# Masks by a minimum after the exponential, slopes inside the banded product, value products three units behind

## The edit

- The triangle products and the SMASK products are gone, and with them IDENTB, TRI and SMASK.
- A new constant KEEP holds 3e38 where a key is kept and 0 where it is not. After the exponential, VectorE takes the minimum of PT and KEEP in place, for the diagonal units of group A and for every unit of group B.
- SWK and SWQ become one tile per key head with all 128 partitions: 64 rows of data, 4 rows of positions and slopes (loaded once), zeros elsewhere. The product over 128 rows gives the scores with the slope term. SWK holds two groups in turn.
- The bias additions that write SWK and SWQ are split in two, one half of the partitions on ScalarE and the other on VectorE.
- The rope projection WINR is read 128 columns wide instead of 64.
- LAG is 3 instead of 2, and there are four PT tiles instead of three; NQ is 9 instead of 10, NSQ 5 instead of 6. The search for the arena's places has another seed.

```diff
-    rnd = np.random.RandomState(1)
+    rnd = np.random.RandomState(3)
...
+        for kv in range(2):
+            a, v = region(f"SWK{kv}", [128, 1024], BF16, "sa012x3y")
...
+            a, v = region(f"SWQ{kv}", [128, 4, 4, 128], BF16, "sa012x3y")
...
-        for i in range(3):
+        for i in range(4):
             v, b = tile1(f"PT{i}", [128, 2, 512], BF16, "012x3y")
...
-        NQ = 10
+        NQ = 9
...
-        NSQ = 6
+        NSQ = 5
...
+        def winr2(k):
+
+            return WINR[:, k * 64:k * 64 + 128]
...
             def swq_after(c4):
                 def f(b):
-                    plus("act" if c4 % 2 == 0 or G == 0 else "dve", SWQ[:, :, c4, :],
-                         bk(b).rearrange("p (a b) -> p a b", a=4, b=128), 6 + c4, [bankb[b]], [bSWQ[c4]])
+                    for kv in range(2):
+                        r = (kv * 64, kv * 64 + 64)
+                        plus("dve" if kv else "act", SWQ[kv][r[0]:r[1], :, c4, :],
+                             bk(b, r).rearrange("p (a b) -> p a b", a=4, b=128), 6 + c4, r, [bankb[b]], [bSWQ[kv][c4]])
...
-            kr = it(group(rot, (64, 128), None, [(WINR[:, k, :], HT[:, k, :], [bWINR, bHT[k]]) for k in range(8)], rope_after))
+            kr = it(group(rot, None, None, [(winr2(k), HT[:, k, :], [bWINR, bHT[k]]) for k in range(8)], rope_after))
...
-        LAG = 2
+        LAG = 3
...
-                for (idx, c0, c1) in u.msk:
-                    b = u.pair[idx]
-                    S.op("pe", lambda h, b=b, c0=c0, c1=c1: h.matmul(bk(b, None, (c0, c1)), lhsT=IDENTB, rhs=TRI[:, 0:c1 - c0],
-                                                                     start=False, stop=True, skip_group_check=True),
-                         r=[bIDENT, bTRI], w=[bankb[b]])
...
-                    mm(b, None, None, SWK[r0:r1, tkt * 128:(tkt + 1) * 128], qv, True, False, [bSWK[tkt // 4]] + bSWQ)
-                    mm(b, None, None, IDENTB, SMASK[:, idx, kv, :], False, True, [bIDENT, bSM])
+                    mm(b, None, None, SWK[kv][:, tkt * 128:(tkt + 1) * 128], qv, True, True,
+                       [bSWK[kv][tkt // 4], bSWKa[kv], bSWQa[kv]] + bSWQ[kv])
...
+        def emit_keep(u):
+
+            p = u.pt
+            if u.kind == "mla":
+                if u.keep is None:
+                    return
+                n, c = u.keep
+                v = PT[p][:, 0:n, 0:c]
+                m = rap(KEEP_E0 + 128, [[256, n], [1, c]])
+            else:
+                i0 = 0 if u.n > 0 else 1
+                v = PT[p][:, i0:2, :].rearrange("p a (g q) -> p a g q", g=4, q=128)
+                m = rap(KEEP_E0 + i0 * 128, [[128, 2 - i0], [0, 4], [1, 128]])
+            S.op("dve", lambda h: h.tensor_tensor(out=v, in0=v, in1=m, op=ALU.min), r=[bPT[p], bKEEP], w=[bPT[p]])
...
             run_deferred()
             fill(c / 2)
+            if len(pending) > 1:
+                emit_keep(pending[-2])
             pending.append(u)
             if len(pending) > LAG:
                 emit_pv(pending.pop(0))
```

More of the change, by code:

```diff
@@ L270, in build_program @@
     win_d = din("win", [11 * 128, 1024])
-    winr_d = din("winr", [128, 512])
+    winr_d = din("winr", [128, 576])
     wqb_d = din("wqb", [128, 3072])
@@ L276, in build_program @@
     wdn_d = din("wdn", [4 * 128, 8192])
-    identf_d = din("identf", [128, 128])
     csx_d = din("csx", [128, T])
-    tri_d = din("tri", [128, 256])
-    smask_d = din("smask", [128, 2048])
+    keep_d = din("keep", [128, 640])
+    auxk_d = din("auxk", [4, 1024])
+    auxq_d = din("auxq", [8, 2048])
     out_d = nc.dram_tensor("out", [NG * 128, KC * 512], F32, kind="ExternalOutput").ap()
@@ L303, in tile1 @@
             return v, Buf(name, a)
-        IDENTB, bIDENT = tile1("identb", [128, 128], BF16, PH_ALL)
         ONESB, bONES = tile1("onesb", [128, 128], BF16, PH_ALL)
@@ L383, in build_program @@
             bVones.append(Buf(f"Vones{g}", a))
-        a_SWK, SWK = region("SWK", [128, T], BF16, "a012x3y")
-        bSWK = [Buf(f"SWK{g}", a_SWK) for g in range(NG)]
+        SWK, bSWK, bSWKa, SWQ, bSWQ, bSWQa, ZEROS = [], [], [], [], [], [], []
+        for kv in range(2):
+            a, v = region(f"SWK{kv}", [128, 1024], BF16, "sa012x3y")
+            SWK.append(v)
+            bSWK.append([Buf(f"SWK{kv}_{g}", a) for g in range(2)])
+            bSWKa.append(Buf(f"SWKa{kv}", a))
+            ZEROS.append((AR.ap(a, [128, 512], F32), bSWKa[kv], kv))
+            a, v = region(f"SWQ{kv}", [128, 4, 4, 128], BF16, "sa012x3y")
+            SWQ.append(v)
+            bSWQ.append([Buf(f"SWQ{kv}_{c}", a) for c in range(4)])
+            bSWQa.append(Buf(f"SWQa{kv}", a))
+            ZEROS.append((AR.ap(a, [128, 1024], F32), bSWQa[kv], kv))
         a_SWV = AR.alloc("SWV", 16 * 192 * 2, "sa012x3y")
@@ L389, in build_program @@
         SWV_E0 = a_SWV.lo // 2
[L390 to L393, removed]
+        a_KEEP, KEEP = region("KEEP", [128, 640], BF16, "sa012x3y")
+        bKEEP = Buf("KEEP", a_KEEP)
         ESK, bESK = tile1("ESK", [128, 512], F32, "sa012x3y")
         PT, bPT = [], []
-        for i in range(3):
+        for i in range(4):
             v, b = tile1(f"PT{i}", [128, 2, 512], BF16, "012x3y")
@@ L422, in build_program @@
             bWIN.append(b)
-        WINR, bWINR = tile1("WINR", [128, 8, 64], BF16, "sa012x")
+        a_WINR, WINR = region("WINR", [128, 576], BF16, "sa012x")
+        bWINR = Buf("WINR", a_WINR)
         WKV, bWKV = tile1("WKV", [128, 2, 1024], BF16, "sa012x")
@@ L590, in swa_streams, with plus @@
         def swa_streams(G, rot):
-            def plus(eng, out, in_, m, r, w):
+            def plus(eng, out, in_, m, rows, r, w):
+                bias = BCOL[rows[0]:rows[1], m:m + 1]
                 if eng == "act":
-                    S.op("act", lambda h: h.activation(out=out, in_=in_, func=AF.Identity, bias=BCOL[:, m:m + 1]), r=r + [bBCOL], w=w)
+                    S.op("act", lambda h: h.activation(out=out, in_=in_, func=AF.Identity, bias=bias), r=r + [bBCOL], w=w)
                 else:
-                    S.op("dve", lambda h: h.tensor_scalar(out=out, in0=in_, scalar1=BCOL[:, m:m + 1], scalar2=None, op0=ALU.add),
+                    S.op("dve", lambda h: h.tensor_scalar(out=out, in0=in_, scalar1=bias, scalar2=None, op0=ALU.add),
                          r=r + [bBCOL], w=w)
             def swk_after(b):
-                plus("act" if G == 0 else "dve", SWK[:, G * 512:(G + 1) * 512], bk(b), 5, [bankb[b]], [bSWK[G]])
+                for kv in range(2):
+                    r = (kv * 64, kv * 64 + 64)
+                    plus("dve" if kv else "act", SWK[kv][r[0]:r[1], G % 2 * 512:(G % 2 + 1) * 512], bk(b, r), 5, r, [bankb[b]], [bSWK[kv][G % 2]])
             def swq_after(c4):
                 def f(b):
-                    plus("act" if c4 % 2 == 0 or G == 0 else "dve", SWQ[:, :, c4, :],
-                         bk(b).rearrange("p (a b) -> p a b", a=4, b=128), 6 + c4, [bankb[b]], [bSWQ[c4]])
+                    for kv in range(2):
+                        r = (kv * 64, kv * 64 + 64)
+                        plus("dve" if kv else "act", SWQ[kv][r[0]:r[1], :, c4, :],
+                             bk(b, r).rearrange("p (a b) -> p a b", a=4, b=128), 6 + c4, r, [bankb[b]], [bSWQ[kv][c4]])
                 return f
@@ L780, in build_program @@
         S.op("dve", lambda h: h.memset(ONESB, 1.0), w=[bONES])
+        for v, b, kv in ZEROS:
+            S.op("dve", lambda h, v=v, kv=kv: h.memset(v[64 - 64 * kv:128 - 64 * kv, :], 0.0), w=[b])
         S.op("act", lambda h: h.activation(out=SILU, in_=CCOL, func=AF.Silu), r=[bCOLS], w=[bSILU])
@@ L799, in build_program @@
             win_dma(blk)
-        S.dma("pool", lambda h: h.dma_start(out=WINR.rearrange("p a b -> p (a b)"), in_=winr_d), bWINR, w=[bWINR])
+        S.dma("pool", lambda h: h.dma_start(out=WINR, in_=winr_d), bWINR, w=[bWINR])
         for i in range(4, 8):
@@ L805, in build_program @@
         S.dma("pool", lambda h: h.dma_start(out=WQB.rearrange("p a b -> p (a b)"), in_=wqb_d), bWQB, w=[bWQB])
-        S.dma("pool", lambda h: h.dma_start(out=IDENTB, in_=identf_d), bIDENT, w=[bIDENT])
-        S.dma("pool", lambda h: h.dma_start(out=TRI, in_=tri_d), bTRI, w=[bTRI])
+        S.dma("pool", lambda h: h.dma_start(out=KEEP, in_=keep_d), bKEEP, w=[bKEEP])
         for blk in (6, 7, 8, 9, 10):
             win_dma(blk)
-        S.dma("pool", lambda h: h.dma_start(out=SMASK.rearrange("p a b c -> p (a b c)"), in_=smask_d), bSM, w=[bSM])
+        for kv in range(2):
+            r0 = 64 - 64 * kv
+            S.dma("pool", lambda h, kv=kv, r0=r0: h.dma_start(out=SWK[kv][r0:r0 + 4, :], in_=auxk_d), bSWKa[kv], w=[bSWKa[kv]])
+            S.dma("pool", lambda h, kv=kv, r0=r0: h.dma_start(out=SWQ[kv][r0:r0 + 4, :, :, :].rearrange("p a b c -> p (a b c)"),
+                                                              in_=auxq_d[4 * kv:4 * kv + 4, :]), bSWQa[kv], w=[bSWQa[kv]])
```

(56 more changed lines are left out.)

## What the kernel has to compute

```python
# group A: 8 heads, 64 + 32 (rope) wide, dense causal
sc = (einsum(qn, k_nope) + einsum(qp, k_pe)) * scale
sc = where(kpos <= qpos, sc, -inf)
p  = softmax(sc);  out = p @ v
# group B: 8 query heads on 2 key heads, 64 wide, window 128, own + previous block of 128
sc = einsum(qb, kw) * 64 ** -0.5 - slopes * dist          # dist = t - s
sc = where((dist >= 0) & (dist < 128), sc, -inf)
p  = softmax(concat([sc, sink]))[..., :-1];  out = p @ vw
```

## The kernel as it stood

| | before |
|---|---|
| time, median of 3 runs | 948.97 us |
| the profiled execution's own time | 948.9 us |
| its span, slowest core | 947.4 us (cores 942.5 to 947.4) |
| PE busy | 857.4 us, 91%, 4421 matmuls |
| ACT busy | 501.2 us, 53% |
| DVE busy | 358.9 us, 38%, 562 instructions |
| POOL busy | 170.5 us, 18% |
| PE in the chain that ended last | 79% |

### Profiler output for the unedited kernel

The page is one execution under the profiler, slowest core; times in us unless marked ns, Lnnn a source line. Parts: engine busy times, 40 slices in busy tenths (PEclk is TensorE's granted clock), DMA queues, the critical chain, the costliest instruction groups (busy, mean ns, idle before and its releaser), DMA issues.

```text
span 947.4 us, 13047 instructions; the slowest of 8 cores (942.5 to 947.4 us)
## 1 busy us (share of the span) xinstructions
PE 857.4 (91%) x4421; PEld 385.7 (41%) x4421; DVE 358.9 (38%) x562; ACT 501.2 (53%) x741; POOL 170.5 (18%) x180
## 2 busy tenths in 40 slices
PE   1768879897999899999998999999999999999994
PEld 0324333433444344443443444444444444444441
DVE  1262765636453641224852122221112222111566
ACT  3055465557677878886887323234432323445543
POOL 6040212112111110245760000000000000003331
PEclk9969979989999999999999999999999999999997
DMA  8993323342311034204928005050043100000224
GB/s 183 170 173 97 101 45 56 77 95 51 57 23 23 1 89 90 90 1 167 166 54 148 1 1 89 1 90 1 15 76 55 34 1 1 1 1 1 90 89 178
DMA packets 13744, 63.50 MB, mean 67 GB/s; under 512 B 1776, under 2 KB 2032, under 8 KB 9968
## 3 DMA queue, kind: packets, MB, share of 16 engines
q0 software_dynamic: 8352, 36.41, 22.9%
q1 hardware_dynamic: 5328, 26.27, 7.9%
HBM read 90.69 MB, written 8.39 MB: 105 GB/s over the span
## 4 chain that ended last, share of the span: by engine, by line
PE 79%; ACT 7%; DVE 5%; DMA 4%; issue 4%; POOL 1%; DVEq 0%; ACTq 0%; POOLq 0%
PE ps L495 68%; PE ps L988 5%; PE ps L941 5%; DMA arena<-wada 4%; ACT arena L972 3%; DVE arena L1291 1%; PE ps L948 1%; ACT arena L1241 1%; DVE arena L550 1%; DVE arena L1024 1%; ACT arena L1004 1%; ACT arena L505 1%; ACT arena L499 1%; ACT arena L682 1%; DVE arena L1022 0%
## 5 line engine op out<-in xcount | busy, mean ns | idle before, releaser
L495 PE MATMUL ps<-arena 128*128 128x512 bf16 (+4 forms) x3685 | 765.1, 351 | 74.4 <-DMA arena<-wada 24.5
L495 PEld LDWEIGHTS ps<-arena 128*128 128x128 bf16 (+1 forms) x3685 | 322.5, 99 | 472.3 <-issue 150.5
L1273 DVE SCALAR_TENSOR_TENSOR arena<-ps,arena 128x512 f32<-128x512 f32 x128 | 95.7, 749 | 312.8 <-PE ps L495 312.8
L972 ACT ACTIVATE arena<-ps 128x1024 bf16<-128x1024 f32 x158 | 158.5, 1020 | 82.1 <-PE ps L495 44.0
L1260 ACT ACTIVATE arena<-ps 128x512 f32<-128x512 f32 x128 | 76.1, 595 | 210.0 <-PE ps L495 209.6
L641 POOL TENSOR_TENSOR arena<-arena 128x512 f32<-128x512 f32 (+2 forms) x49 | 65.2, 1331 | 183.4 <-ACT arena L1121 181.8
L941 PE MATMUL ps<-arena 128*128 128x512 bf16 (+1 forms) x320 | 87.6, 356 | 4.6 <-ACT arena L972 4.4
L1261 ACT ACTIVATE arena<-arena 128x512 bf16<-128x512 f32 x128 | 80.5, 629 | 11.9 <-ACT arena L1260 0.3
L988 PE MATMUL ps<-arena 128*128 128x512 bf16 (+1 forms) x320 | 85.6, 349 | 0.0
L980 POOL TENSOR_TENSOR arena<-arena 128x512 bf16<-128x512 f32 x32 | 41.3, 1292 | 191.5 <-ACT arena L979 171.7
L1121 ACT ACTIVATE arena<-arena 128x512 bf16<-128x512 f32 x56 | 35.3, 630 | 40.4 <-DVE arena L1273 35.8
(11 more groups left out here) (62 smaller groups left out, 337.2 us busy)
## 6 DMA issues: line engine op xcount, KB each, us to landing
arena<-wada POOLq DMA_DIRECT2D x24, 512.0 KB, 6.9
arena<-xt SPq DMA_DIRECT2D x8, 1024.0 KB, 8.9
arena<-xt SPq DMA_DIRECT2D x4, 2048.0 KB, 9.0
arena<-wup POOLq DMA_DIRECT2D x8, 1024.0 KB, 13.3
arena<-wdn POOLq DMA_DIRECT2D x8, 1024.0 KB, 18.9
out<-arena SPq DMA_DIRECT2D x12, 512.0 KB, 2.7
arena<-win POOLq DMA_DIRECT2D x11, 256.0 KB, 40.3
arena<-wo POOLq DMA_DIRECT2D x1, 2048.0 KB, 21.8
```

What stands on the lines that cost most here:

```text
L495: S.op("pe", lambda h: h.matmul(bk(bank, rows, cols), lhsT=lhsT, rhs=rhs, start=start, stop=stop), r=r, w=[bankb[bank]])
L972: S.op("act", lambda h: h.activation(out=PT[p][:, :, c0:c1], in_=PS[:, b0:b0 + 2, c0:c1], func=AF.Exp, scale=sc), r=[bankb[b0], bankb[b0 + ...
L1273: S.op("dve", lambda h, b=b, fb=fb: h.scalar_tensor_tensor(out=X1T[G][:, fb, :], in0=bk(b), scalar=MODCOL[:, 40 + fb:41 + fb], in1=X1T[G][ ...
```

## Expected

TensorE was taken to set the pace, busy 366.21 of 400 us between 100 and 500 us. Savings of 27, 7 and about 3 us made 37, of which 24 were taken as realised: 925 us, between 914 and 937.

## Measured

Run time stayed within half a per cent, down by 0.26%.

The changed kernel takes 0.9974 of the time before, 95% interval 0.9965 to 0.9984: 946.4 us against 948.9, a gain of 2.5 us where 24 were forecast. A median over all executions includes some in which one die was slowed, so the times in this text are the ratio of the undisturbed executions times 948.9 us.

The account below looks back on a forecast made before the run.

Parts of the forecast that it names:

- Together 37 us: Work leaving TensorE: 27 us from banded score and mask pairs, 7 us from triangles, about 3 us from the rope product.
- I take 24 of the 37 us as realised: About two thirds of TensorE's saving becomes gain; ScalarE, from 71% to about 77%, makes TensorE wait for some exponentials.
- That puts it near 277 of some 375 us, not the longest engine: VectorE's load, from 200.06 us between 100 and 500 us, gains 43 us, about 24 and about 10, yet is not longest.
- the danger: In the first group, VectorE busy 32.32 of 50 us, minima may delay evictions that free the filler's two banks; no price.
- The third unit of lag covers the minimum's own latency.: In the attention units, the longer lag was to hide the time each minimum takes; no size given.
- The way to the other side: Minima delay evictions and exponentials' consumers; TensorE's idle doubles, clock drops, 37 us return as waits: about 955 us; slower 0.03.

## Looking back

### Why the prediction was wrong

The forecast was 925 us, by 24 us; measured were 946.4, by 2.5.

**The main cause.** The masks' minima on VectorE, which the prediction took to lie off the path, cost 20.7 us. With all 96 of them left out and nothing else changed (but the slopes set to zero), the kernel took 925.7 us; with the same minima in the same places of VectorE's queue, but with no other engine waiting for what they write, it took 941.6. VectorE works through one queue in order, and its evictions free the PSUM banks that TensorE's next products write to. The change as a whole added 54 us to it (358.9 to 412.7 us busy), 41 of them by the minima, and TensorE's waits for VectorE went from 16.0 to 45.0 us; without the minima they were 26.0. TensorE's mean clock went from 0.970 to 0.959 on the cores shown, and was 0.965 without the minima.

**What was right.** "Together 37 us" leave TensorE: its busy time less what the clock cost (1 minus the mean clock, times the span, an estimate) went from 829.0 to 790.8 us, about 38. A banded score over 64 rows and its mask over 128 rows had started 0.33 us apart each, where two products of 128 rows start 0.215 us apart; putting the mask products back at full width, onto the same banks, cost 21 us of that work, where 62 x 0.215 and 32 x 0.215 make 20. In that kernel eight products in a row, scores and masks among them, took 1.89 us from 425.49 us on, which is seven steps of 0.215 and 0.38 for the last. So the longer step went with the alternation of 64 and 128 rows, and not with two products onto one bank. The Trainium skill, "TensorEngine Tiling (Array Packing)", "Key Properties", says that changing the tiling mode drains the engine; the trace before agrees, with 0.33 us for a step that otherwise takes 0.215.

**What came out by luck.** "I take 24 of the 37 us as realised" fits a kernel without the minima (925.7 us), but not for the reason given, that exponentials on ScalarE would be waited for. Without the minima TensorE waited 3.2 us longer for ScalarE than before (33.6 to 36.8) and 10.0 longer for VectorE (16.0 to 26.0): what was lost beside the minima was lost for the most part at VectorE too.

**The step that failed.** "That puts it near 277 of some 375 us, not the longest engine": VectorE's total was taken as what matters, and its gain of work has no term in the sum. The total was too high if anything (the minima are 50 us, not 67, since they were priced by an operation on f32 where they work on bf16, and VectorE was busy 249 of the 400 us from 100 to 500), and still the conclusion was wrong. A queue of 62% mean load, with evictions and minima in bursts, makes the engine that needs its evictions wait. In one burst at the end of the last group of queries, from 428 to 436 us, VectorE was busy for 7.8 of 8 us and TensorE for 3.0. The prediction did name the danger, an in-order queue whose evictions come late, but for the first group alone and at no price. There the minima mattered little by the traces: from 100 to 150 us TensorE was busy 42.12 us before the change, 36.51 with it and 37.60 with the minima left out.

**"The third unit of lag covers the minimum's own latency."** It did so only in part. TensorE waited 20.1 us for minima; with each minimum put ahead of the filler's evictions it waited 7.8 us for them, and the kernel took 940.3 us, 6.1 less.

**The way to the other side** was described as it happened, more idle time and a lower clock, but it was given a chance of 3% at 955 us, a time for which no sum is given, and not used to lower the forecast. The idle time grew by 23.9 us and not by 90, and the clock took about 10 by the estimate on the cores shown.

**Whether moving the masks pays at all.** It does not. With the masks back as products on TensorE, at full width and with the slopes in the score product, the kernel took 939.7 us: 14.0 us for the products against 20.7 for the minima. The gain of the change is in the rest of it, which took 9.2 us off. The 128-row products are what takes work from TensorE there; their share of the 9.2 was not measured apart from the lag, the tiles and the places.

**Open.** Even without minima, idle time is 10.8 us above that of the kernel before (100.8 against 90.0), and 10.0 us more of TensorE's waits name VectorE. The split bias additions (VectorE 372 us busy there, against 359), the smaller rings, the lag, the new places in the arena and a TensorE that runs into its suppliers sooner are candidates, and none was tried alone. How much of the 20.7 us is the clock is an estimate too: about 6 on the cores shown.

### What to carry to other kernels

Before work is moved from the engine that sets the pace to a less busy one, ask what the queue of that engine frees for the first: if its evictions free PSUM banks, each microsecond added there may cost half a microsecond of time at a mean load of 62%, long before it is the busiest. Price the move in the fullest burst, not by totals, and compare it with a saving on the pacing engine itself: here, giving a product its full 128 rows and folding the slopes into the rows that were empty, which in this kernel still put 13 us more on VectorE (359 to 372). Put an operation that a product will wait for ahead of the evictions that wait for filler; here that was worth 6 us.

### What the runs showed of the hardware

The runs show two things that the prediction did not reckon with. A two-input minimum of 128x1024 bf16 took 0.69 us, no longer than the 693 ns of a two-input operation on 512 f32 columns; the Trainium skill, "VectorE: DVE Perf Modes", "What auto-detection actually checks", gives two-input operations a double rate where every tensor is 16-bit with step one, and the trace agrees. And the same minimum took 1.47 us, or 3.19 for two (at 429.39 us), where operations of GpSimd on SBUF tiles ran over it, as here:

```profile
424.02 1.15 POOL L659 TENSOR_TENSOR arena<-arena 128x512 f32<-128x512 f32 x1
...
424.26 1.47 DVE L1009 TENSOR_TENSOR arena<-arena 128x1024 bf16<-128x1024 bf16 x1 [0.30 <-ACT arena L990]
```

If the minimum had begun its 0.69 us when GpSimd ended, at 425.17, it would have ended at 425.86; it ended at 425.73. The Trainium skill, "SBUF — State Buffer", "SBUF: two separate sides", describes an exclusive lock between GpSimd and a VectorE operation with two SBUF inputs, the later one blocked for the whole instruction; the trace agrees to 0.13 us, and the profile's spans of GpSimd are rough. Over the 30 large minima the mean is 775 ns, so this adds some 2.5 us (an estimate, (775 - 690) x 30 ns) and is no main cause.
